# Head sums in four column groups, one-product spreads, and gates in row groups, in a two-block transformer kernel

**Profiler page.** One profiled execution on the slowest core, in us unless ns is written; L12 is line 12 of the kernel. 1 busy time (PEld: TensorE's weight loads), 2 busy tenths in 40 slices (PEclk: granted clock), 3 DMA queues, 4 the chain that ended last, 5 costly groups with the idle time before them and its releaser, 6 DMA issues.

```text
span 1309.3 us, 20832 instructions
## 1 busy us (share of the span) xinstructions
PE 1256.6 (96%) x8366; PEld 1002.7 (77%) x8366; DVE 709.4 (54%) x834; ACT 546.1 (42%) x737; POOL 523.0 (40%) x238
## 2 busy tenths in 40 slices
PE   6989999888899999999999999999999999999997
PEld 5767758677777877788888888888776777777876
DVE  7898767858568532336224143154567845443742
ACT  5434343243343433543222122235332458886242
POOL 3433322800166732364444444445444332223444
PEclk9999999899999999999999999999999999999999
DMA  6552111110044221122222322222322321112222
GB/s 243 190 145 89 65 48 65 50 35 5 25 174 146 97 78 51 63 89 101 96 99 96 99 96 97 97 97 98 137 97 81 97 89 50 64 65 74 97 88 80
DMA packets 35099, 119.52 MB, mean 91 GB/s; under 512 B 4544, under 2 KB 4800, under 8 KB 34624
## 3 DMA queue, kind: packets, MB, share of 16 engines
q1 hardware_dynamic: 30624, 106.31, 24.2%
q10 hardware_dynamic: 4384, 11.93, 2.8%
HBM read 110.62 MB, written 2.10 MB: 86 GB/s over the span
## 4 chain that ended last, share of the span: by engine, by line
PE 79%; DVE 15%; ACT 3%; issue 2%; DMA 0%; POOL 0%; DVEq 0%; SPq 0%; ACTq 0%
PE banks L1417 20%; PE banks L1418 19%; PE banks L1419 19%; DVE y_mid L849 2%; PE banks L1440 1%; PE banks L1441 1%; PE banks L1442 1%; PE banks L1883 1%; PE banks L1899 1%; DVE tmp L849 1%; PE banks L1988 1%; PE banks L1973 1%; DVE qk L849 1%; DVE yk L849 1%; DVE x_res L857 1%
## 5 line engine op out<-in xcount | busy, mean ns | idle before, releaser
L369 POOL TENSOR_TENSOR w_lo<-w_raw,w_hi 128x1024 fp32r<-128x1024 f32 x144 | 352.5, 2449 | 541.8 <-ACT w_hi L420 541.8
L420 ACT ACTIVATE w_hi<-w_raw 128x1024 fp32r<-128x1024 f32 x144 | 152.7, 1061 | 318.2 <-PE banks L1419 205.2
L1419 PE MATMUL banks<-a_hi,w_lo 128*128 128x512 f32 x608 | 237.2, 390 | 0.0
L1417 PE MATMUL banks<-a_hi,w_hi 128*128 128x512 f32 x576 | 230.1, 399 | 4.9 <-DVE qk L849 4.2
L1418 PE MATMUL banks<-a_lo,w_hi 128*128 128x512 f32 x576 | 224.7, 390 | 0.0
L1419 PE MATMUL banks<-b_hi,w_lo 128*128 128x512 f32 x384 | 149.4, 389 | 0.0
L849 DVE TENSOR_TENSOR x_res<-banks,x_res 128x512 f32<-128x512 f32 x62 | 42.9, 691 | 181.1 <-PE banks L1419 179.1
L1417 PEld LDWEIGHTS banks<-a_hi,w_hi 128*128 128x128 f32 x576 | 108.4, 188 | 37.3 <-issue 13.0
L1419 PEld LDWEIGHTS banks<-a_hi,w_lo 128*128 128x128 f32 x608 | 114.3, 188 | 24.4
L369 POOL TENSOR_TENSOR w_lo<-w_raw,w_hi_mlp 128x1024 fp32r<-128x1024 f32 x36 | 87.3, 2424 | 108.3 <-ACT w_hi_mlp L420 108.3
L1418 PEld LDWEIGHTS banks<-a_lo,w_hi 128*128 128x128 f32 x576 | 108.5, 188 | 21.1 <-issue 0.2
(11 more groups left out here) (377 smaller groups left out, 2379.9 us busy)
## 6 DMA issues: line engine op xcount, KB each, us to landing
w_raw<-in_weights SPq DMA_DIRECT2D x188, 512.0 KB, 3.2
x_in<-in_x SPq DMA_DIRECT2D x4, 512.0 KB, 7.9
decay<-in_decay ACTq DMA_DIRECT2D x1, 2048.0 KB, 10.2
rot<-raw SPq DMA_DIRECT2D x32, 64.0 KB, 2.4
x_res<-in_x ACTq DMA_DIRECT2D x4, 512.0 KB, 5.1
consts<-in_consts SPq DMA_DIRECT2D x1, 1209.0 KB, 11.8
q_twice<-q_twice ACTq DMA_DIRECT2D x8, 128.0 KB, 2.4
k_stack<-qk_lo ACTq DMA_DIRECT2D x8, 128.0 KB, 2.3
```

Source lines behind the costliest of these rows:

```text
L369: nc.gpsimd.tensor_tensor(o, a, b, op).then_inc(S(name), 1)
L420: return nc.scalar.activation(o, a, f, **kw)
L1417: mm(o, high[:, w], hi[:, kc, :], start=kc == first, stop=False)
L1419: done = mm(o, w_lo[:, s % 4, w], hi[:, kc, :], start=False, stop=kc == last)
```

**Old kernel.**

- time, median of 3 runs: 1315.06 us (1312.68 to 1319.68)
- the profiled execution: its time, its span: 1311.14 us, 1309.3 us
- granted TensorE clock, mean: 0.992
- TensorE, VectorE, ScalarE, GpSimd busy: 96%, 54%, 42%, 40%
- chain that ended last, by engine: TensorE 79%, VectorE 15%, ScalarE 3%, issue 2%
- VectorE busy tenths, seven slices of 33 us from 0 to 229 us: 7 8 9 8 7 6 7
- gate products, lines 1480 and 1481, records: 8 of about 592 ns, 8 of about 640 ns

**Reference program.**

```python
def head_group_norm(y, w, b, eps):            # retention, and the recurrence's output
    mu = jnp.mean(yf, axis=-1, keepdims=True)
    var = jnp.mean(jnp.square(yf - mu), axis=-1, keepdims=True)
    yn = ((yf - mu) * lax.rsqrt(var + eps)).reshape(B, S, H * d)
...
def rwkv7_mixer(...):
    p = token_shift(p, mu)                     # p + (prev - p) * mu
    ...
    g = jax.nn.sigmoid(g_lr) @ g_up            # g_lr: 160 features
    kk = kk / jnp.maximum(jnp.sqrt(jnp.sum(jnp.square(kk), axis=-1, keepdims=True)), 1e-12)
...
    q = axial_rope(rmsnorm_2(q.reshape(B, S, N_Q_HEADS, HEAD_DIM), q_gain), row_ang, col_ang)
    k = axial_rope(rmsnorm_2(k.reshape(B, S, N_KV_HEADS, HEAD_DIM), k_gain), row_ang, col_ang)
```

**Patch.** Four things. First, `sel` now writes 32 rows for each tile, into the tile's own 32 partitions of the bank (its own group of 32 columns of the array), where before all tiles were accumulated into the same 10 or 16 rows; each head's sum stands on two rows. Root, reciprocal and split then run over 128 partitions. Second, the split writes the rounded value on one of the two rows and the remainder on the other, so a spread is one product of 128 rows in place of two of 8 to 16 rows. Third, the gates' 32 short features are kept as four blocks of 128 tokens on 32 partitions each; the short part is four products on four row groups, and the long part is cut to 128 columns as well, all into banks 2 to 5. Fourth, all gates are computed at S_PREP + 3, after ScalarE has taken the eight banks of the rates, where before they were made in two steps, at S_PREP + 3 and + 4.

```diff
...
         g_in = at("g_in", 52, [P, KC, 32])
+        g_cur = at("g_cur", 53, [P, P + 1])
         tmp = at("tmp", 148, [P, 1, T])
...
                     actv(low[:, 1, :], low[:, 1, :], sigmoid).then_inc(A("low_act"), 1)
-                    actv(low[0:32, 2, :], low[0:32, 2, :], sigmoid).then_inc(A("low_act"), 1)
+                    actv(low[:, 2, 0:P], low[:, 2, 0:P], sigmoid).then_inc(A("low_act"), 1)
                 if s in (S_PREP + 1, S_PREP + 2):
...
                         actv(k_mul[:, i, :], ax[:, i, :], ACT.Identity, bias=one_ka[:, i:i + 1], scale=V("k_a", i)).then_inc(A("k_mul_ready"), 1)
-                if s in (S_PREP + 3, S_PREP + 4):
-                    for f in (2 * (s - S_PREP) - 6, 2 * (s - S_PREP) - 5):
-                        act.wait_ge(S("lora_done"), 2 * NF + f + 1)
-                        actv(gx[:, f, :], psum[6 + f % 2][:], copy).then_inc(A("lora_ready"), 1)
+                if s == S_PREP + 3:
+                    act.wait_ge(S("lora_done"), 3 * NF)
+                    for t in range(TT):
+                        actv(gx[:, :, t * P:(t + 1) * P], psum[2 + t][:].rearrange("p (f c) -> p f c", f=NF), copy).then_inc(A("lora_ready"), 1)
                 if s == S_PREP + 4:
                     for f in range(NF):
                         act.wait_ge(S("kk0_ready"), 2 * f + 2)
                         actv(sqk[:, f, :], kk[:, f, :], square).then_inc(A("sqk_ready"), 1)
                 if s == S_PREP + 5:
                     act.wait_ge(S("var_done"), 1)
-                    actv(kg_sd[0:16, :], psum[6][0:16, :], sqrt, bias=C("kg_eps")[0:16], scale=C("kg_scale")[0:16]).then_inc(A("sd_ready"), 1)
+                    actv(kg_sd[:], psum[6][:], sqrt, bias=C("kg_eps"), scale=C("kg_scale")).then_inc(A("sd_ready"), 1)
                 if s == S_PREP + 6:
...
             act.wait_ge(S("var_done"), 2)
-            actv(hsd[0:8, :], psum[2][0:8, :], sqrt, bias=C("eps64")[0:8], scale=1.0 / HD).then_inc(A("sd_ready"), 1)
+            actv(hsd[:], psum[2][:], sqrt, bias=C("eps64"), scale=1.0 / HD).then_inc(A("sd_ready"), 1)
             split_hi(S_MK + 4)
...
                     act.wait_ge(S("var_done"), 3)
-                    actv(rn2[0:10, :], psum[6][0:10, :], sqrt, bias=C("eps6")[0:10], scale=1.0 / HD).then_inc(A("sd_ready"), 1)
+                    actv(rn2[:], psum[6][:], sqrt, bias=C("eps6"), scale=1.0 / HD).then_inc(A("sd_ready"), 1)
                 if S_U < s <= S_GA:
...
-            def split(hi, lo, a):
+            def split_rows(hi, both, a):
                 step(cp(hi, a))
-                return tt(lo, a, hi.bitcast(F32), ALU.subtract)
+                return stt(both, hi.bitcast(F32), C("neg_lo", 0, 1), a, ALU.mult, ALU.add)
...
                     if i == 0:
-                        g, g_prev = shift[0:32, 0, 1:T + 1], shift[0:32, 0, 0:T]
+                        step(nc.vector.memset(g_cur[0:32, 0:1], 0.0))
                         for t in range(TT):
                             q, c = slice(32 * t, 32 * t + 32), slice(t * P, (t + 1) * P)
-                            step(tt(g[:, c], psum[6][q, 0:P], rstd[q, c], ALU.mult))
-                        step(tt(tmp[0:32, 0, :], g_prev, g, ALU.subtract))
-                        stt(low[0:32, 2, :], tmp[0:32, 0, :], V("mu", 2)[0:32], g, ALU.mult, ALU.add).then_inc(D("low_ready"), 1)
+                            step(tt(g_cur[q, 1:P + 1], psum[6][q, 0:P], rstd[q, c], ALU.mult))
+                            if t < TT - 1:
+                                step(cp(g_cur[32 * t + 32:32 * t + 64, 0:1], g_cur[q, P:P + 1]))
+                        step(tt(tmp[:, 0, 0:P], g_cur[:, 0:P], g_cur[:, 1:P + 1], ALU.subtract))
+                        stt(low[:, 2, 0:P], tmp[:, 0, 0:P], V("mu", 2), g_cur[:, 1:P + 1], ALU.mult, ALU.add).then_inc(D("low_ready"), 1)
                     if i == 1:
...
                     dve.wait_ge(S("sd_ready"), 1)
-                    step(ts(kg_rn[0:16, :], kg_sd[0:16, :], C("kg_min")[0:16], None, ALU.max))
-                    step(recip(kg_rn[0:16, :], kg_rn[0:16, :]))
-                    split(kg_hi[0:16, :], kg_lo[0:16, :], kg_rn[0:16, :]).then_inc(D("rn_ready"), 1)
+                    step(ts(kg_rn[:], kg_sd[:], C("kg_min"), None, ALU.max))
+                    step(recip(kg_rn[:], kg_rn[:]))
+                    split_rows(kg_hi[:], kg_both[:], kg_rn[:]).then_inc(D("rn_ready"), 1)
                 if s in (S_PREP + 6, S_PREP + 7):
...
                     dve.wait_ge(S("sd_ready"), 2)
-                    step(recip(hrn[0:8, :], hsd[0:8, :]))
-                    split(hrn_hi[0:8, :], hrn_lo[0:8, :], hrn[0:8, :]).then_inc(D("rn_ready"), 1)
+                    step(recip(hrn[:], hsd[:]))
+                    split_rows(hrn_hi[:], hrn_both[:], hrn[:]).then_inc(D("rn_ready"), 1)
                 if n >= 4:
...
                         dve.wait_ge(S("sd_ready"), 4)
-                        step(recip(rn2[0:10, :], rn2[0:10, :]))
-                        split(rn2_hi[0:10, :], rn2_lo[0:10, :], rn2[0:10, :]).then_inc(D("rn_ready"), 1)
+                        step(recip(rn2[:], rn2[:]))
+                        split_rows(rn2_hi[:], rn2_both[:], rn2[:]).then_inc(D("rn_ready"), 1)
                 elif s < S_GB:
...
             def output_gates(f):
-                mm(psum[6 + f % 2][:], g_up[:, 0, f * P:(f + 1) * P], low[:, 1, :], start=True, stop=False)
-                mm(psum[6 + f % 2][:], g_up[0:32, 1, f * P:(f + 1) * P], low[0:32, 2, :], start=False, stop=True).then_inc(S("lora_done"), 1)
+                c = slice(f * P, (f + 1) * P)
+                for t in range(TT):
+                    mm(psum[2 + t][:, c], g_up[:, 0, c], low[:, 1, t * P:(t + 1) * P], start=True, stop=False)
+                for t in range(TT):
+                    q = slice(32 * t, 32 * t + 32)
+                    last = mm(psum[2 + t][:, c], g_up[q, 1, c], low[q, 2, 0:P], start=False, stop=True)
+                last.then_inc(S("lora_done"), 1)
...
-            def spread_parts(o, f, hi, lo):
-                heads = spread_r[0:hi.shape[0], f * P:(f + 1) * P]
-                mm(o, heads, hi, start=True, stop=False)
-                return mm(o, heads, lo, start=False, stop=True)
+            def spread_parts(o, f, both):
+                return mm(o, spread_r[:, f * P:(f + 1) * P], both, start=True, stop=True)
             def spread(f, k, name):
-                spread_parts(psum[6 + f % 2][:], k + f, kg_hi[0:16, :], kg_lo[0:16, :]).then_inc(S(name), 1)
+                spread_parts(psum[6 + f % 2][:], k + f, kg_both[:]).then_inc(S(name), 1)
+            def head_sums(o, f, half, sq, start=True, stop=True):
+                return mm(o[32 * f:32 * f + 32, :], C("sel", 32 * half, 32), sq, start=start, stop=stop)
...
                 if s == S_PREP + 3:
+                    pe.wait_ge(S("lora_ready"), 2 * NF)
+                    for f in range(NF):
+                        output_gates(f)
+                if s == S_PREP + 5:
                     pe.wait_ge(S("y_ret_out"), NF)
-                    output_gates(0)
-                    output_gates(1)
-                if s == S_PREP + 4:
-                    pe.wait_ge(S("lora_ready"), 2 * NF + 2)
-                    output_gates(2)
-                    output_gates(3)
-                if s == S_PREP + 5:
-                    pe.wait_ge(S("lora_ready"), 3 * NF)
                     for f in range(NF):
-                        mm(psum[6][0:16, :], C("sel_g", 16 * f, 16), qk[:, f, :], start=f == 0, stop=False)
+                        head_sums(psum[6], f, 1, qk[:, f, :], stop=False)
                     for f in range(NF):
                         pe.wait_ge(S("sqk_ready"), f + 1)
-                        last = mm(psum[6][0:16, :], C("sel_k", 16 * f, 16), sqk[:, f, :], start=False, stop=f == NF - 1)
+                        last = head_sums(psum[6], f, 0, sqk[:, f, :], start=False)
                     last.then_inc(S("var_done"), 1)
                 if s == S_PREP + 6:
+                    pe.wait_ge(S("lora_ready"), 3 * NF)
                     cumulate(0)
...
                         pe.wait_ge(S("gn_sq"), f + 1)
-                        last = mm(psum[2][0:10, :], C("sel", 10 * f, 10), gsq[:, f, :], start=f == 0, stop=f == NF - 1)
+                        last = head_sums(psum[2], f, 0, gsq[:, f, :])
                     last.then_inc(S("var_done"), 1)
                 if s in (S_MK + 3, S_MK + 4):
                     pe.wait_ge(S("rn_ready"), 2)
                     for f in (0, 1) if s == S_MK + 3 else (2, 3):
-                        spread_parts(psum[4 + f][:], f, hrn_hi[0:8, :], hrn_lo[0:8, :]).then_inc(S("gn_spread_done"), 1)
+                        spread_parts(psum[4 + f][:], f, hrn_both[:]).then_inc(S("gn_spread_done"), 1)
             pe.wait_ge(S("y_ready"), 2)
...
                 mm(psum[2 + f % 2][:], C("swap_ax"), qk2[:, f, :], start=True, stop=True).then_inc(S("rot_done"), 1)
```

(25 more changed lines are left out.)

**Effect.** Faster: a run takes 1.0% less time than it did.

| | changed kernel | kernel before |
|---|---|---|
| median | 1299.70 us (1298.60 to 1303.59, 4 runs) | 1313.87 us (1310.21 to 1319.68, 4 runs) |
| ratio, 95% interval | 0.9898 (0.9875 to 0.9922) | |
| a later comparison, on another occasion | 1300.09 us (4 runs), ratio 0.9896 (0.9862 to 0.9930) | 1312.23 us (13 runs) |
| span of the first and of the second profiled execution | 1301.8, 1298.8 us | 1309.3, 1313.3 us |

The change takes 1.0% off, about 13.5 us (1313.87 x 0.0102 = 13.4), with an interval from 10 to 16 us. The first pair of profiles differs by 7.5 us only, the second pair by 14.5 us; the second is near the medians, and why they differ is read further down.

A forecast was written before the change was run, and what follows sets the result against it. TensorE, 96% busy, was taken as the bound, except from 225.9 us on, where VectorE is. 15.3 us off TensorE, at most 1 us added and 3 to 4 us lost gave 11 us: 1304.5 us, range 1298 to 1311.

The forecast's parts named there:

- the 4 to 5 us that were taken as lost: Whole kernel: 3 to 4 us lost to waiting for VectorE, plus at most 1 us of added copies, clearing and gate wait.
- three places of sums lose 10.0 us of TensorE: Head sums: first 7.0 to 2.0 us, recurrence's norm 3.55 to 1.1, second block 4.45 to 1.9; 10.0 us in all.
- 0.57 us for eight products: Small gate input on four column groups: eight 128-column products in 0.57 us, read as about 0.14 us a product.
- the worst case, 1322 us: Column groups don't overlap at 512 columns with 128 rows; gates' ScalarE wait and 16 weight loads cost 6 us more.
- the sums of the recurrence's norm and those of the second block land whole: Norm's sums feed steps TensorE waits for, second block's lie among slabs: savings 3.55 to 1.1 and 4.45 to 1.9 us land.
- of some 9 us gained ahead of the stretch that VectorE sets: Ahead of 225.9 us: about 9 us gained, 3 to 4 us lost as waiting for VectorE.
- the gates' new wait for ScalarE: At the gates: TensorE waits for all eight ScalarE evictions; with three copies and a clearing at most 1 us.
- the terms named for it, 5.0, 2.3 and 0.9: Ahead of 225.9 us: first sums from 7.0 to 2.0 us, gates 2.3 us off, spreads at 0.23 us each.
- A busy share of 70%: VectorE, about 70% busy in the 33 us ahead of 225.9 us, given with the 3 to 4 us lost.
- spreads of one product bring 0.23 us each: 17 spreads each lose one product of 0.23 us: 3.9 us, of which 0.9 us lies in VectorE's stretch.
- the gates in row groups save 2.3 us: Gates: short part 4.2 us in all to 1.7 us, long part 3.6 us at 0.22 us a product; 2.3 us off.

**Why the prediction was right, and where it was not.**

The forecast was 1304.5 us, 10.6 us below the 1315.06 us known then, in a range of 1298 to 1311. The time is 1299.7 us, 14.2 us below the median of its comparison, or 13.4 by the ratio. The direction held, and the sums brought what was forecast of TensorE; the whole was forecast about 3 us too small. Most of that is one term, the 4 to 5 us that were taken as lost, and smaller errors in the other terms partly cancel.

**The main cause.** The changed kernel is faster mainly because float32 head sums, which TensorE made one after another, now run at once on four groups of 32 columns. Four sums over 128 rows and 512 tokens took 3.55 us and take 1.04 us, a factor of 3.4. With all else of the change kept, and each sum made with weights of 128 columns that are zero outside its own 32, so that all of them need the whole array, the kernel took 1311.26 us against 1314.59 us before. The column groups so carry 9.8 of 13.4 us by the ratios (with an interval of some 6 to 13), and 7.2 of 10.8 us by those stretches of the traces that repeat. The Trainium skill, "TensorEngine Tiling (Array Packing)", § Theoretical Speedup, gives up to 4x for a side of at most 32; the trace, at 3.4x, agrees with "up to".

**Step: three places of sums lose 10.0 us of TensorE, estimated from eight small products on column groups.** Right in size: 3.54 and 3.43 us became 1.1 and 1.0, 3.55 became 1.04, 4.45 became 1.88, together 10.0 us. Products of 128 columns that ran at once in the kernel before were a fair scale for 512 columns. Two figures beside it don't come out: 0.57 us for eight products is 0.07 us each and not 0.14 (the 1.1 us for four sums follow from 0.07, and eight sums would be 2.3 and not 2.0), and the time of the worst case, 1322 us, doesn't follow from its terms. Without the 10.0 us, 5.3 us of gain are left, and 6 us of added cost make about 1316. That case was that the groups don't overlap at 512 columns; with the overlap taken away by hand the kernel still took 3.3 us less than before.

**Step: the sums of the recurrence's norm and those of the second block land whole.** Right for the second block: the changed kernel's lead, read at the end of the same weight slab (one of the 188 sets of products that both kernels share), grew there by 2.75 and 2.55 us in two pairs of traces, with 2.57 us saved. Wrong for the recurrence's norm: of a saved 2.51 us only 1.17 and 1.15 were left at the end of the next slab, since TensorE came early and stood 1.3 us for the low part of the weights that GpSimd makes. With these four sums alone put back on 128-wide weights the kernel was 2.0 us slower by its ratio, with an interval of some -1.5 to 5.5 us, so what of them reaches the end stays open.

**Step: of some 9 us gained ahead of the stretch that VectorE sets (from 225.9 us on in the kernel before), 3 to 4 us turn into waiting for VectorE, and at most 1 us goes to the gates' new wait for ScalarE.** This term was mis-sized most. The 9 us were near (the terms named for it, 5.0, 2.3 and 0.9, make 8.2): between slab 20, which is ahead of the gates, and slab 26 TensorE worked 8.7 us less. The loss was 1.9 us and not 4 to 5: 1.3 us of waiting for ScalarE and 0.6 us for VectorE's split. So the changed kernel entered the stretch 6.7 us ahead, in both pairs of traces. By window (window: length, busy time and count of TensorE, its weight loads, VectorE, ScalarE and GpSimd, granted clock, DMA share, GB/s), the kernel before and the changed kernel:

```profile
167.31:225.49 58.18, 58.18 (x249) 39.24 (x248) 38.38 (x37) 24.09 (x33) 14.91 (x6) 1.00 0.17 55
```

```profile
167.46:218.92 51.46, 49.52 (x293) 40.38 (x292) 38.81 (x37) 24.11 (x33) 14.64 (x6) 1.00 0.18 62
```

VectorE has the same work in both, and its idle time falls from 19.8 to 12.7 us: the gain comes out of it. A busy share of 70% was taken for a limit, but VectorE's timeline of the kernel before (start, length, what it does, in brackets the idle time ahead and who ended it) shows what it waited for:

```profile
187.10 0.69 DVE L849 TENSOR_TENSOR shift<-banks,rstd 128x512 f32<-128x512 f32 x1 [5.51 <-PE banks L1419]
...
194.87 0.47 DVE L853 TENSOR_SCALAR kg_rn<-kg_sd,consts 16x512 f32<-16x512 f32 x1 [3.60 <-ACT kg_sd L420]
```

It stood idle for 5.5 us for TensorE's slab, which came late behind the gates, and for 3.6 us for the root of the very sums. When the sums end sooner, root, reciprocal and split start sooner, and that idle time goes first.

**Step: spreads of one product bring 0.23 us each, 3.0 us outside VectorE's stretch and none in it.** None in it was right: VectorE was 6.56 us ahead at the start of its stretch and 6.54 us at the end. The price was too low. With every spread of the changed kernel made twice, each extra product over 128 rows stood in the chain with 0.23 us. The spreads of the kernel before worked on 8 to 16 rows, though, and there the first of them and the first full-height product behind them took 0.43 us in place of 0.23 (start, length, line; 1494 and 1495 are a spread's two products, 1417 and 1418 the slab's):

```profile
203.26 0.43 PE banks L1494
203.69 0.23 PE banks L1495
203.93 0.23 PE banks L1494
204.16 0.23 PE banks L1495
204.39 0.43 PE banks L1417
204.82 0.23 PE banks L1418
```

With the one product over 128 rows the two extra amounts of 0.2 us are gone: two spreads in a row take 0.46 us, and the full-height products behind them lose nothing (eight of 128 columns behind such a pair take 1.78 us and took 1.98). That saves 0.86 us and not 0.46, and the lead grew by 0.87 us at the slab where nothing was waited for. Elsewhere part of it was lost again to waits: the nine spreads outside both VectorE's stretch and the stretch that scatters brought 2.3 us in the end, where 0.23 us each make 2.1. That the sum comes out near is luck: the price was about half of the true one, and the loss was left out.

**Step: the gates in row groups save 2.3 us.** TensorE's part went from 8.0 to 6.2 us: the short part from 1.05 to 0.43 us a tile, the long part from 0.86 or 1.06 to 1.09 or 1.16. Of that, 1.3 us went into the wait for ScalarE and the rest into a split of VectorE that met an instruction of GpSimd and took 2.94 us in place of 0.75. With the gates alone put back the kernel took 1302.32 us, a ratio of 0.9905 beside 0.9898 and 0.9896: no part of the gain that can be told from 0.

**What the first trace hides.** The first pair of traces showed 7.5 us, half of the measured difference. Up to slab 26 and from slab 140 on both pairs agree (10.8 us gained). In between one pair lost 2.9 us and the other gained 2.2, and the 5.1 us between them have three parts. 2.0 us arise in the recurrence, where no line of the change is: it took 112.3 and 113.8 us in the kernel before and 114.3 and 113.8 us in the changed kernel, with VectorE's busy time the same in both traces of each kernel to 0.1 us and 10.2 us at the lower clock in all four, so neither explains it. 1.4 us are the changed kernel's between slabs 32 and 46, 52.8 and 51.4 us, with VectorE busy for 44.1 and 42.4 us: some of its instructions take 0.4 to 0.8 or 2.5 to 2.8 us as GpSimd's happen to fall. The last 1.6 us are the clock in the kernel before. Near 374 us its first trace and its second have these granted clocks (the third number from the end; columns as above):

```profile
370.00:378.00 8.00, 6.47 (x36) 5.80 (x35) 3.48 (x3) 3.38 (x4) 6.58 (x3) 0.79 0.34 120
```

```profile
370.00:382.00 12.00, 10.25 (x51) 8.81 (x49) 5.33 (x7) 3.58 (x5) 8.08 (x4) 0.72 0.26 89
```

0.79 of 8 us is 3.4 us at 1.2 GHz in place of 2.4 GHz, and 0.72 of 12 us is 6.7 us; half of such a time is lost where TensorE has work, 1.7 and 3.4 us. The changed kernel had some 6.8 us at the lower clock here in both traces, in the first in two pieces, at 368 us (0.76 of 7 us) and at 399 us:

```profile
399.00:403.00 4.00, 3.80 (x10) 3.04 (x11) 3.79 (x3) 1.06 (x1) 4.00 (x3) 0.57 0.06 25
```

and in the second in one piece, at 380 us:

```profile
380.00:387.00 7.00, 6.04 (x14) 4.79 (x15) 6.57 (x7) 2.19 (x3) 2.73 (x2) 0.51 0.13 50
```

At 399 us in one and at 380 us in the other the clock went down to its lower level right behind a wait of TensorE of 2.9 and 2.7 us. So of the 2.9 us that the first pair lost, about 1.7 are one piece more at the lower clock than the kernel before had in the same trace pair.

**What stays open.** How much of the sums of the recurrence's norm, and of the four spreads behind them, reaches the end; what moves the recurrence by up to 2 us between executions; and why the medians (13.4 us by the ratio) stand about 2.6 us above the 10.8 us of the parts that agree, which is within the interval.

**What to carry to other kernels.**

Where several products have at most 32 output rows and are independent, give each its own group of 32 columns and of partitions instead of adding them in one place: four 512-column float32 sums then cost little more than one, and the steps behind them over 128 partitions cost no more than over 8. Having each sum on two rows, one to be rounded and one to hold the rest, halves the products that spread it, and makes them full in height, so that TensorE doesn't pay for going to a few rows and back. Before you write off a gain because an engine behind it is 70% busy, look at what that engine's idle time waits for: if it waits for the very thing that gets faster, the gain goes through. And where VectorE and GpSimd both work on SBUF, take a second trace before you explain 2 or 3 us.

**What the runs showed of the hardware.**

- VectorE's instructions with two inputs in SBUF and GpSimd's elementwise instructions wait for one another. Counted over the first trace of the changed kernel: of 75 two-input adds and multiplies that touch no PSUM and overlap one of GpSimd's, 30 took over 2 us; of 118 that overlap none, not one did (median 0.69 us); of 133 with an operand in PSUM that overlap, not one did either. A rounding copy of one input took 0.43 us alone and, in one case beside GpSimd, 2.54 us. The Trainium skill, "SBUF — State Buffer", § Who interferes with whom, has VectorE and GpSimd share one port pair, with one of them blocked for the whole instruction. The trace agrees that one waits for the other: one split of VectorE took 2.94 us beside an instruction of GpSimd of 2.35 us, and with the gates put back the same split took 0.75 us and GpSimd's instruction 2.94. Which one waits can't be read from the starts in the profile, where VectorE's is 0.04 and 0.05 us ahead, in the same order in both.
- Root and reciprocal cost the same over 8, 16 or 128 partitions: the reciprocal took 3.34 us on 8x512 and on 16x512 and 3.35 us on 128x512, the root 0.68 us on 8x512 and 0.69 us on 128x512.
- Four column groups of float32 products ran 3.4 times as fast as one after another at 512 columns (1.04 us for 3.55), and four row groups of 32 rows made four 128-column products in 0.43 us, where one 512-column product over the same 32 rows took 1.05 us.
- Going from full-height products to products over a few rows and back cost 0.2 us each way: in the kernel before the first of a run of 16-row products took 0.43 us where the next took 0.23, and so did the first full product behind it. With spreads over all 128 rows neither is there.
